# A two-layer diffusion trunk on eight cores: the last gated adds between the half-sum adds

## The edit

VectorE's order at the end of layer 1. `da`, `db` and `ds` are the half-sum adds of groups 0, 1 and 2. Before: all half-sum adds of groups 0 and 1, all gated pairs of group 0, all half-sum adds of group 2, the gated pairs of groups 1 and 2. Now group 0's pairs stand one by one between group 1's half-sum adds from its third on, and group 1's pairs between group 2's from its third on; pairs 6 and 7 of a group have no half-sum add behind them, since the generator is at its end. The other engines' programs are as they were.

```diff
         da, db, ds = down_last(1, 0), down_last(1, 1), down_last(1, 2)
         pull(da, 8)
-        pull(db, 8)
+        pull(db, 2)
         for c in range(8):
             added(("f", 1, 0), 0, c, 512, 0)
-        pull(ds, 8)
-        for g in (1, 2):
-            x0, W = span(1, g)
-            for c in range(8):
-                added(("f", 1, g), g, c, W, x0)
+            pull(db, 1)
+        pull(ds, 2)
+        for c in range(8):
+            added(("f", 1, 1), 1, c, 512, 0)
+            pull(ds, 1)
+        for c in range(8):
+            added(("f", 1, 2), 2, c, 256, 128)
```

## The program it belongs to

```python
    x = x + g1 * rms_norm(mixed, norm_g[1])
    h = rms_norm(x, norm_g[2]) * (1 + sc2) + sh2
    gate, up = jnp.split(h @ w_gu, 2, axis=-1)
    f = (jax.nn.silu(gate) * up) @ w_down
    x = x + g2 * rms_norm(f, norm_g[3])
    return x, kv
```

## Baseline

| what | value |
|---|---|
| time, median of 3 runs | 1500.53 us |
| lowest and highest run | 1477.41, 1596.1 us |
| profiled execution | 1475.24 us |
| its span, slowest core (core 1) | 1473.7 us |
| spans of the eight cores | 1461.6 to 1473.7 us |
| TensorE busy | 1246.1 us, 85% of the span |
| VectorE busy | 528.6 us, 36% |
| ScalarE busy | 589.1 us, 40% |

### One profiled run, no edit

The page is one execution under the profiler, slowest core; times in us unless marked ns, Lnnn a source line. Parts: engine busy times, 40 slices in busy tenths (PEclk is TensorE's granted clock), DMA queues, the critical chain, the costliest instruction groups (busy, mean ns, idle before and its releaser), DMA issues.

```text
span 1473.7 us, 20681 instructions; the slowest of 8 cores (1461.6 to 1473.7 us)
## 1 busy us (share of the span) xinstructions
PE 1246.1 (85%) x7322; PEld 611.0 (41%) x7322; DVE 528.6 (36%) x1075; ACT 589.1 (40%) x1152; POOL 69.3 (5%) x132
## 2 busy tenths in 40 slices
PE   1489988888786899999999997778788799999892
PEld 0233444343343344444454443344345365555442
DVE  1222465543744242100122365534545421022236
ACT  2334575446776441122111356634586512211131
POOL 1000001000000000000011000000000010000100
PEclk7699998999988899999999999969687999999996
DMA  8937657160000314232976432104003053431403
GB/s 151 222 65 187 129 93 128 33 112 1 1 1 1 58 16 76 43 60 48 163 134 120 74 63 53 34 23 87 1 1 58 0 92 60 72 62 25 79 23 120
DMA packets 31379, 101.95 MB, mean 69 GB/s; under 512 B 6960, under 2 KB 10160, under 8 KB 25520
## 3 DMA queue, kind: packets, MB, share of 16 engines
q0 software_dynamic: 20480, 78.79, 31.5%
q1 hardware_dynamic: 10800, 21.85, 4.4%
HBM read 167.87 MB, written 11.53 MB: 122 GB/s over the span
## 4 chain that ended last, share of the span: by engine, by line
PE 75%; DVE 8%; ACT 6%; issue 5%; DMA 5%; DVEq 0%; ACTq 0%; SPq 0%; POOL 0%; POOLq 0%
PE ps L369 36%; PE ps L460 14%; PE ps L436 6%; PE ps L531 4%; PE ps L375 3%; DMA s_ring<-modw 2%; PE ps L364 2%; PE ps L628 2%; DVE s_tdve L1306 2%; DVE s_x L1308 2%; PE ps L616 1%; PE ps L647 1%; PE ps L744 1%; PE ps L384 1%; ACT s_sqr L885 1%
## 5 line engine op out<-in xcount | busy, mean ns | idle before, releaser
L369 PE MATMUL ps<-s_h,s_ring 128*128 128x512 bf16 (+1 forms) x2736 | 576.0, 371 | 21.3 <-ACT s_h L903 9.5
L369 PEld LDWEIGHTS ps<-s_h,s_ring 128*128 128x128 bf16 x2736 | 269.8, 100 | 309.5 <-issue 46.6
L1463 DVE TENSOR_TENSOR s_r<-s_tact,ps 128x512 bf16<-128x512 f32 (+1 forms) x132 | 85.0, 644 | 465.1 <-PE ps L369 442.5
L460 PE MATMUL ps<-s_r,s_ring 128*128 128x512 bf16 (+1 forms) x1056 | 222.1, 368 | 9.0 <-DMA s_ring<-w_down 9.0
L1019 ACT ACTIVATE s_tact<-ps 128x512 f32<-128x512 f32 (+1 forms) x132 | 74.0, 561 | 314.6 <-PE ps L369 313.2
L460 PEld LDWEIGHTS ps<-s_r,s_ring 128*128 128x128 bf16 x1056 | 105.1, 100 | 118.5 <-issue 14.3
L907 ACT ACTIVATE s_m<-ps 128x512 f32<-128x512 f32 (+2 forms) x128 | 70.7, 553 | 159.9 <-PE ps L460 80.2
L364 PE MATMUL ps<-s_sqr,s_ones 128*128 128x512 bf16 (+1 forms) x200 | 72.7, 390 | 50.9 <-ACT s_sqr L885 49.5
L436 PE MATMUL ps<-s_h,s_ring 128*128 128x512 bf16 (+1 forms) x384 | 89.5, 380 | 8.2 <-ACT s_h L968 6.0
L885 ACT ACTIVATE s_sqr<-s_m 128x512 bf16<-128x512 f32 (+1 forms) x104 | 60.6, 596 | 82.0 <-DVE s_m L1471 81.9
L903 ACT ACTIVATE s_h<-s_tdve,s_mpar 128x512 bf16<-128x512 f32 (+1 forms) x96 | 65.4, 707 | 52.5 <-DVE s_tdve L1298 52.5
(11 more groups left out here) (119 smaller groups left out, 965.5 us busy)
## 6 DMA issues: line engine op xcount, KB each, us to landing
s_ring<-modw POOLq DMA_DIRECT2D x24, 1024.0 KB, 10.3
s_ring<-w_gu POOLq DMA_DIRECT2D x44, 512.0 KB, 6.2
s_ring<-w_down POOLq DMA_DIRECT2D x32, 352.0 KB, 5.9
s_ring<-w_in POOLq DMA_DIRECT2D x10, 1024.0 KB, 9.7
s_x<-xp SPq DMA_DIRECT2D x2, 2048.0 KB, 11.9
s_ring<-w_out POOLq DMA_DIRECT2D x4, 1024.0 KB, 9.1
yT<-s_x SPq DMA_DIRECT2D x16, 256.0 KB, 2.0
s_x<-xe SPq DMA_DIRECT2D x1, 2048.0 KB, 40.7
```

What stands on the lines that cost most here:

```text
L369: m = e.matmul(out, wv[:, k, c0:c0 + 128], h[:, k, s0:s0 + W], start=k == 0, stop=k == 7)
L460: m = e.matmul(bk[:, 0:W], wv[:, j, :], hid(j, g, W), start=j == 0, stop=j == JH - 1)
L1463: e.tensor_tensor(hid(j, g, W), TA[ks][:, 0:W], PS[ku][:, 0:W], ALU.mult).then_inc(*DVE_DONE.mark(("hid", l, g, j), ("free", ku), ("free", ...
```

## On the chip

The edit saved 1.1% of the run time.

| | before | after |
|---|---|---|
| time, median of 6 runs each | 1480.32 us | 1461.09 us |
| profiled execution | 1475.24 us | 1460.46 us |
| span of its slowest core | 1473.7 us (core 1) | 1458.9 us (core 4) |
| stretch S, all cores | 41.2 to 42.3 us | 25.31 to 25.33 us |

The ratio of times is 0.9886, with a 95% interval of [0.9872, 0.9899]: 1.1% faster, some 17 us. A few executions of either kernel are slower, with a lower granted clock on the cores of one die; the medians are over all executions, while the ratio leaves those out.

What follows compares the result with a forecast made beforehand. VectorE and TensorE taking turns at the end was the bound: VectorE's queue behind 1429.90 falls from 41.70 to 24.79 us (8.75 hidden pairs, 8.16 gaps); 1475.24 - 16.9 = 1458.3 us, range 1453 to 1476.

Steps and rivals of the forecast that it cites:

- The sum: VectorE's work behind 1429.90, at the end of layer 1, goes from 41.70 to 24.79 us, a gain of 16.9 us.
- Part 1: Group 0's pairs between group 1's half-sum adds: six pairs go wholly beside matmuls, 8.75 us leave VectorE's queue.
- Part 2: Group 1's pairs between group 2's half-sum adds: VectorE is the bound at 1.80 us a chunk; gaps lose 8.16 us.
- (c): In group 1, pairs delay half-sums so TensorE stands for each; only part 2's 8.2 us remain, 1467.1 us; chance 0.04.
- (a): In group 2, TensorE falls to 1.2 GHz; up to 2.7 us lost, time 1461.0 us at most; chance 0.10.
- (b): TensorE gives up full clock already in group 1; last half-sum 21.7 us late, end at 1480.1 us; full form's chance 0.03.
- milder form of (b): Clock lower by a fifth from group 1 on, six chunks costing 3.6 us in all, time 1461.9 us; chance 0.03.

Runs made afterwards that it cites:

- e9: Changed kernel with two extra 256-column VectorE instructions behind each of group 0's pairs 0 to 5; stretch S 25.30 to 25.32 us.
- e6: Changed kernel with one extra 256-column VectorE instruction behind each of group 1's pairs 0 to 5; stretch S 27.32 to 27.33 us.
- e2: Changed kernel with group 0's pairs back in one piece, only group 1's interleaved; ratio to before 0.9958, stretch S 34.5 to 34.8 us.
- e1: Changed kernel with only group 0's pairs interleaved, group 2's half-sum adds in one piece; ratio to before 0.9940, stretch S 30.90 to 30.95 us.
- e4: Changed kernel with each pair's product issued ahead of the add of the pair before; ratio to before 0.9862, stretch S 21.84 to 21.88 us.
- e3: Changed kernel with all half-sum adds first, then all 24 pairs; ratio to before 1.0027, stretch S 42.13 to 42.15 us.
- e5: Changed kernel with one extra 256-column VectorE instruction behind each of group 0's pairs 0 to 5; stretch S 25.67 to 25.69 us.

## Looking back

### Why the prediction was right, and where it was off

**The sum.** Forecast was a VectorE queue of 24.79 us behind 1429.90, so with the 0.61 us of the last half-sum 25.40 for S; measured 25.32. The gain in S is 16.99 us against 16.9, and the timed ratio gives 1.14% against 1.15%. Core 1 of before has the longest S, though; the mean of its eight cores is 41.88 us, by which the gain is 16.6. The prediction held that a measurement can't tell less than 2% from no change; here the interval is 0.14% wide to either side, and 1.1% stands clear of it. The absolute time, 1461.09 against 1458.3, is off by the base: the sum started from a profiled execution of 1475.24 us, below the 1480.32 us median of the runs. The two profiled executions differ by only 14.8 us, because core 4 of after came to its last half-sum of group 1 at 1431.54 and core 1 of before at 1429.29: 2.25 us of something ahead of the change, and 16.99 - 2.25 = 14.74. In the profiled executions of all these kernels the slowest core reaches that point anywhere from 1429.29 to 1435.36 us, and the timed ratio has the full 1.14%; so nothing here says that the new order costs time ahead of the end.

**Part 1.** The pairs fit (0.52 us left of 2.59, by e9), the wait for group 0's scale cost nothing (0.39 us to spare), and the six pairs are off the path. e9 shows the cover's edge where the prediction put it.

**Part 2.** VectorE is the bound, at 1.79 us a chunk against 1.80 (e6 shows that it is), TensorE at full clock keeps ahead, and group 2's scale is hidden: it is ready at 1448.57, before the first pair at 1449.38. Two things were off without moving the sum. TensorE's waits were forecast under 0.6 us each; the first three are 0.25 to 0.30 us, the last two 1.52: behind chunk 7 it has only sums left, and these come at VectorE's pace. And the split of the gain, 8.75 for hidden pairs and 8.16 for gaps, was right as a sum over the whole change but not as a price of each part: rival (c) took 8.2 us as what part 2 alone is worth, and e2 gives 7.5, e1 11.4 for part 1.

**What was missed** is no step of the forecast but a limit it set: "it can hardly be beaten" holds for that order of instructions only. The queue was not without a gap: 0.19 us of each pair was a wait for its own result, 0.10 of it idle time between the two rows, and e4 took it out.

**Rivals.** (a) and (b): the granted clock stayed 1.00 on all eight cores, from 18 us ahead of group 1's last half-sum to 14 us behind it. The milder form of (b) was the Trainium skill's current limit (TensorE: Matmul & The Clock Gate, section "Seeing it yourself"), by which the prediction's estimate of the time was about 1462, with a clock of 13/16 from 1414 on; this trace does not agree, at 1.00 with TensorE busy for 15.89 of 16 us and VectorE for 10.95. (c): the half-sums stayed on time. The other idea, that TensorE's wait was itself the cost, fell with e3.

**Open:** the pause of 0.37 us in e5. It depends on how many instructions are there and where they stand. One transfer of the instruction queue lands 0.9 us behind it. The changed kernel has no pause and such a transfer too, 1.6 us later, counted from group 1's last half-sum; no run here ties the two.

### What to carry to other kernels

At a kernel's end ask which engine still has work when the last matmul is done, and count that queue; a long wait of the busiest engine can vanish with nothing gained (e3), and time can be gained while it stays (e2). Put the work of a finished group between the steps of the next one, one piece per step, as long as piece and step together stay under the other engine's time for a step. In a queue that sets the end, put another instruction between a result and its reader.

### What the runs showed of the hardware

On VectorE an instruction that waits for the result of the one before it starts 0.85 us behind a 512-column product, an independent one 0.66 us behind it; at 256 columns a pair takes 0.925 us dependent and 0.731 staggered. The difference, 0.19 us, is the same at both widths. The Trainium skill says of a semaphore after each of eight copies that it "costs nothing extra here" (VectorE: DVE Perf Modes, section "The DRAIN you can't avoid"). Here the semaphores are the same in the changed kernel and in e4; what differs is whether the next instruction waits for the one just issued, and that costs 0.19 us. The copies' result can't be carried over to such a wait: by it, e4 would have gained nothing from its order within the pairs, and its step of group 2 fell from 1.79 to 1.60 us.

VectorE at 12.83 of 14 us and 16 transfer engines at 131 GB/s slowed neither each other nor TensorE. In the changed kernel product and half-sum rows of 512 columns are 0.75 and 0.69 us long, and eleven matmuls of 512 columns 2.54 us (beside 67 GB/s) and of 256 columns 1.36 us (beside 131 GB/s), as before at full clock; a store of 256 KB still lands in 2.0 us.
